# The causal depthwise convolution of gated DeltaNet moved from VectorE to TensorE as diagonal-weight matmuls

### What is the reference?

```python
def causal_depthwise_conv(u, w):
    k_width, channels = w.shape
    return lax.conv_general_dilated(
        u, w[:, None, :].astype(u.dtype), window_strides=(1,), padding=[(k_width - 1, 0)],
        dimension_numbers=('NWC', 'WIO', 'NWC'), feature_group_count=channels)
...
def gated_deltanet(q, k, v, z, b, a, conv_w, a_log, dt_bias, norm_w):
    ...
    qkv = jax.nn.silu(causal_depthwise_conv(jnp.concatenate([q, k, v], axis=-1), conv_w))
    q, k, v = jnp.split(qkv.astype(f32), 3, axis=-1)
    ...
    q = l2_normalize(heads(q)) * (HEAD_DIM ** -0.5)
    k = l2_normalize(heads(k))
    v = heads(v)
    ...
```

### What was edited?

The four taps of a component become four matmuls that add up in a PSUM bank: the moving operand is the copied tile, now bf16 and shifted by the tap, and the stationary operand a 128x128 diagonal matrix of that tap's weights, 12 of them built at the start of each head by VectorE and GpSimd. The copied tile has two buffers, and GpSimd copies the halo into the next one. Q, K and V have a bank each (0 to 2), z moves to banks 3 and 4, the sums of squares to banks 5 and 6, and Silu reads the convolution out of PSUM. Ln and Exp write tiles of their own.

```diff
@@ -896,11 +896,11 @@
     zs = sb('dzs', [128, NTL, 128], BF16)
     bg = sb('dbg', [128, NTL, 2], F32)
     sc = sb('dsc', [128, 12, NTL], F32)
-    rawb = [[sb('draw%d_%d' % (c, i), [128, 515], F32) for i in range(1)] * 2 for c in range(3)]
-    accs = [[sb('dacc%d_%d' % (c, i), [128, 512], F32) for i in range(1)] * 2 for c in range(3)]
+    rawb = [[sb('draw%d_%d' % (c, i), [128, 515], BF16) for i in range(2)] for c in range(3)]
+    dgw = sb('ddgw', [128, 3, 4, 128], BF16)
     qcs = [[sb('dqc%d_%d' % (c, i), [128, 512], BF16) for i in range(2)] for c in range(2)]
-    sqs = [[sb('dsq%d_%d' % (c, i), [128, 512], BF16) for i in range(1)] * 2 for c in range(2)]
-    rns = [accs[c] for c in range(2)]
+    sqs = [sb('dsq%d' % c, [128, 512], BF16) for c in range(2)]
+    rns = [sb('drn%d' % c, [128, 512], F32) for c in range(2)]
     f32p = [RR([sb('df%d_%d' % (g, i), [128, 128], F32) for i in range(4)], 'df%d' % g) for g in range(GRP)]
     b16p = [RR([sb('db%d_%d' % (g, i), [128, 128], BF16) for i in range(5)], 'db%d' % g) for g in range(GRP)]
     abp = [RR([sb('dab%d_%d' % (g, i), [128, 256], BF16) for i in range(3)], 'dab%d' % g) for g in range(GRP)]
...
@@ -1038,46 +1038,45 @@
         rW = ('wdn', 0)
         S.add('pool', lambda e, W=W, h=h: e.dma_start(out=W[:], in_=C.d_wdn[h], max_dma_last_dim=2056), writes=[rW], ndma=1, semkey=rW)
         for comp in range(3):
+            for k in range(4):
+                _ts(S, 'dve' if (comp + k) % 2 else 'pool', dgw[:, comp, k, :], C.ident_bf[:], cw[:, h, comp, k:k + 1], None, ALU.mult, None,
+                    ['ident', 'dcw'], [('ddgw', comp)])
             S.add('pool', lambda e, comp=comp: e.memset(rawb[comp][0][:, 0:3], 0.0), writes=[('draw', comp, 0, 'h')])
         for tg in range(T // 512):
             tk = slice(tg * 512, (tg + 1) * 512)
             p = tg % 2
             for comp in range(3):
-                bk = comp % 2
                 for c in range(8):
-                    _mm(S, banks[bk][:], W[:, c, comp * 128:(comp + 1) * 128], C.xT[:, c, tk], c == 0, c == 7, [rW, ('xT', c)], [('bank', bk)])
+                    _mm(S, banks[comp][:], W[:, c, comp * 128:(comp + 1) * 128], C.xT[:, c, tk], c == 0, c == 7, [rW, ('xT', c)], [('bank', comp)])
+            for comp in range(3):
                 RAW = rawb[comp][p]
-                rRAW = ('draw', comp, 0)
-                _act(S, RAW[:, 3:515], banks[bk][:], AF.Copy, [('bank', bk)], [rRAW + ('m',)])
-                AC, rAC = accs[comp][p], ('dacc', comp, 0)
-                rd = [rRAW + ('m',), rRAW + ('h',), 'dcw']
-                _ts(S, 'dve', AC[:], RAW[:, 0:512], cw[:, h, comp, 0:1], None, ALU.mult, None, rd, [rAC])
-                for k in range(1, 4):
-                    _stt(S, AC[:], RAW[:, k:k + 512], cw[:, h, comp, k:k + 1], AC[:], ALU.mult, ALU.add, rd + [rAC], [rAC])
+                _act(S, RAW[:, 3:515], banks[comp][:], AF.Copy, [('bank', comp)], [('draw', comp, p, 'm')])
                 if tg < 7:
-                    S.add('pool', lambda e, RAW=RAW: e.tensor_copy(out=RAW[:, 0:3], in_=RAW[:, 512:515]),
-                          reads=[rRAW + ('m',)], writes=[rRAW + ('h',)])
+                    S.add('pool', lambda e, comp=comp, p=p, RAW=RAW: e.tensor_copy(out=rawb[comp][1 - p][:, 0:3], in_=RAW[:, 512:515]),
+                          reads=[('draw', comp, p, 'm')], writes=[('draw', comp, 1 - p, 'h')])
+            for comp in range(3):
+                RAW = rawb[comp][p]
+                for k in range(4):
+                    _mm(S, banks[comp][:], dgw[:, comp, k, :], RAW[:, k:k + 512], k == 0, k == 3,
+                        [('ddgw', comp), ('draw', comp, p, 'm'), ('draw', comp, p, 'h')], [('bank', comp)])
             for t in range(tg * 4, tg * 4 + 4):
-                bk = 2 + (t % 2)
+                bk = 3 + (t % 2)
                 for c in range(8):
                     _mm(S, banks[bk][:, 0:130], C.xT[:, c, t * 128:(t + 1) * 128], W[:, c, 384:514], c == 0, c == 7, [rW, ('xT', c)], [('bank', bk)])
                 _act(S, zs[:, t, :], banks[bk][:, 0:128], AF.Silu, [('bank', bk)], [('dzs', t)])
                 _ts(S, 'dve', bg[:, t, :], banks[bk][:, 128:130], 1.0, None, ALU.mult, None, [('bank', bk)], [('dbg', t)])
-            _act(S, vcT[:, tk], accs[2][p][:], AF.Silu, [('dacc', 2, 0)], [('dvcT', tg)])
+            _act(S, vcT[:, tk], banks[2][:], AF.Silu, [('bank', 2)], [('dvcT', tg)])
             for comp in range(2):
-                _act(S, qcs[comp][p][:], accs[comp][p][:], AF.Silu, [('dacc', comp, 0)], [('dqc', comp, p)])
+                _act(S, qcs[comp][p][:], banks[comp][:], AF.Silu, [('bank', comp)], [('dqc', comp, p)])
             for comp in range(2):
-                QC, SQ = qcs[comp][p], sqs[comp][p]
-                _tt(S, 'pool', SQ[:], QC[:], QC[:], ALU.mult, [('dqc', comp, p)], [('dsq', comp, 0)])
-                _mm(S, banks[comp][:], C.ones_bf[:], SQ[:], True, True, [('dsq', comp, 0), 'ones'], [('bank', comp)])
+                _tt(S, 'pool', sqs[comp][:], qcs[comp][p][:], qcs[comp][p][:], ALU.mult, [('dqc', comp, p)], [('dsq', comp)])
+                _mm(S, banks[5 + comp][:], C.ones_bf[:], sqs[comp][:], True, True, [('dsq', comp), 'ones'], [('bank', 5 + comp)])
             for comp in range(2):
-                RN = rns[comp][p]
-                _act(S, RN[:], banks[comp][:], AF.Ln, [('bank', comp), 'eps'], [('dacc', comp, 0)], bias=C.eps[:, 1:2])
+                _act(S, rns[comp][:], banks[5 + comp][:], AF.Ln, [('bank', 5 + comp), 'eps'], [('drn', comp)], bias=C.eps[:, 1:2])
             for comp in range(2):
-                RN = rns[comp][p]
-                _act(S, RN[:], RN[:], AF.Exp, [('dacc', comp, 0)], [('dacc', comp, 0)], scale=-0.5, bias=(C.eps[:, 2:3] if comp == 0 else None))
+                _act(S, rns[comp][:], rns[comp][:], AF.Exp, [('drn', comp)], [('drn', comp)], scale=-0.5, bias=(C.eps[:, 2:3] if comp == 0 else None))
                 dst, rdst = (qnT, 'dqnT') if comp == 0 else (knT, 'dknT')
-                _tt(S, 'dve', dst[:, tk], qcs[comp][p][:], RN[:], ALU.mult, [('dqc', comp, p), ('dacc', comp, 0)], [(rdst, tg)])
+                _tt(S, 'dve', dst[:, tk], qcs[comp][p][:], rns[comp][:], ALU.mult, [('dqc', comp, p), ('drn', comp)], [(rdst, tg)])
         if DBG['stage'] < 2:
             continue
         allbg = [('dbg', t) for t in range(NTL)]
```

More of the change, by code:

```diff
@@ L832, in host_dn @@
     return m
-DBG = {'heads': NH, 'tiles': T // 128, 'stage': 9}
+DBG = {'heads': NH, 'tiles': T // 128, 'stage': 9, 'neumann': 5}
 def _interleave(gens, weights=None, offsets=None):
@@ L975, in prep @@
         Ak, rAk, Bk, rBk = A[:], rA, B, rB
-        for k in range(5):
+        for k in range(DBG['neumann']):
             b4 = gbank()
```

### Where does the old version spend its time?

The page is one execution under the profiler, slowest core; times in us unless marked ns, Lnnn a source line. Parts: engine busy times, 40 slices in busy tenths (PEclk is TensorE's granted clock), DMA queues, the critical chain, the costliest instruction groups (busy, mean ns, idle before and its releaser), DMA issues. The chain is left out here.

```text
span 4071.6 us, 50528 instructions; the slowest of 8 cores (4049.3 to 4071.6 us)
## 1 busy us (share of the span) xinstructions
PE 2655.9 (65%) x17366; PEld 1676.0 (41%) x17512; DVE 2053.2 (50%) x5939; ACT 1276.5 (31%) x3272; POOL 741.5 (18%) x1070
## 2 busy tenths in 40 slices
PE   0667676666556765676557754774664888888865
PEld 0444444434324432444234422442333555555543
DVE  1463645646445654565456655554553444444445
ACT  0242433424444444444444434442221000000011
POOL 2303011030013211221132202321332000000024
PEclk9878787887765556555665566555666999999987
DMA  7101001010100000000000000002113011111101
GB/s 105 50 1 50 1 22 29 1 32 1 16 0 1 1 11 0 1 1 11 0 1 1 8 4 0 1 1 53 31 31 68 10 27 32 32 32 32 32 31 52
DMA packets 38046, 82.91 MB, mean 20 GB/s; under 512 B 3472, under 2 KB 17296, under 8 KB 37792
## 3 DMA queue, kind: packets, MB, share of 16 engines
q0 software_dynamic: 21072, 43.24, 7.0%
q1 hardware_dynamic: 16720, 36.44, 2.7%
HBM read 114.51 MB, written 8.39 MB: 30 GB/s over the span
## 5 line engine op out<-in xcount | busy, mean ns | idle before, releaser
L770 ACT ACTIVATE PT<-bank 128x512 bf16<-128x512 f32 x544 | 293.0, 597 | 375.9 <-PE bank L757 375.8
L426 PE MATMUL bank<-wd,he 128*128 128x512 bf16 x960 | 238.8, 392 | 196.1 <-DVE he L416 196.1
L411 DVE TENSOR_TENSOR t<-bank,sg 128x512 f32<-128x512 f32 x128 | 88.6, 692 | 463.8 <-PE bank L402 463.7
L786 DVE SCALAR_TENSOR_TENSOR Oacc<-bank,msel,Oacc 128x129 f32<-128x129 f32 x840 | 260.6, 348 | 118.6 <-PE bank L757 96.7
L409 ACT ACTIVATE sg<-bank 128x512 f32<-128x512 f32 x128 | 76.5, 597 | 767.5 <-PE bank L402 574.5
L757 PE MATMUL bank<-mv,PT 128*128 128x129 bf16 x2176 | 229.5, 245 | 108.0 <-ACT PT L770 51.7
L757 PE MATMUL bank<-xT_sb,wdn 128*128 128x512 bf16 x764 | 244.5, 496 | 47.7 <-ACT dacc L770 31.5
L397 PE MATMUL bank<-hT,wg 128*128 128x256 bf16 x2048 | 247.6, 275 | 27.8 <-DMA wd<-w_d 27.8
L402 PE MATMUL bank<-hT,wu 128*128 128x256 bf16 x2048 | 245.1, 273 | 0.0
L757 PEld LDWEIGHTS bank<-mv,PT 128*128 128x128 bf16 x2176 | 158.8, 108 | 194.4 <-DVE Oacc L786 146.6
L397 PEld LDWEIGHTS bank<-hT,wg 128*128 128x128 bf16 x2048 | 202.1, 99 | 81.6 <-DMA wd<-w_d 28.1
(11 more groups left out here) (193 smaller groups left out, 5358.1 us busy)
## 6 DMA issues: line engine op xcount, KB each, us to landing
cos<-c_cos SPq DMA_DIRECT2D x32, 256.0 KB, 2.9
sin<-c_sin SPq DMA_DIRECT2D x32, 256.0 KB, 3.4
xT_sb<-xT POOLq DMA_DIRECT2D x8, 1024.0 KB, 43.1
xt<-x_own SPq DMA_DIRECT2D x16, 512.0 KB, 3.6
wg<-w_g POOLq DMA_DIRECT2D x8, 1024.0 KB, 10.3
wu<-w_u POOLq DMA_DIRECT2D x8, 1024.0 KB, 17.2
wd<-w_d POOLq DMA_DIRECT2D x8, 1024.0 KB, 21.4
out<-ysb SPq DMA_DIRECT2D x16, 512.0 KB, 2.6
```

The lines of the kernel that those rows point to most:

```text
L411: S.add('dve', lambda e, SG=SG, T1=T1: e.tensor_tensor(out=T1[:], in0=banks[5][:], in1=SG[:], op=ALU.mult), reads=[('bank', 5), ('sg', k % ...
L426: S.add('pe', lambda e, yb=yb, HE=HE, tl=tl, half=half, p=p, el=el, jc=jc, first=first, last=last: e.matmul(banks[yb][:], lhsT=HE[:, tl * ...
L770: return S.add('act', lambda e: e.activation(out=out, in_=in_, func=func, scale=scale, **kw), reads=reads, writes=writes)
L786: return S.add('dve', lambda e: e.scalar_tensor_tensor(out=out, in0=in0, scalar=scalar, in1=in1, op0=op0, op1=op1), reads=reads, writes=wr ...
```

### How long did it take before?

| | before |
|---|---|
| time, median of 2 runs | 4070.52 us (4068.13 to 4072.92) |
| profiled execution, its time | 4073.18 us |
| span of its slowest core | 4071.6 us |
| TensorE matmul busy | 2655.9 us (65%) |
| VectorE busy | 2053.2 us (50%) |
| ScalarE busy | 1276.5 us (31%) |
| GpSimd busy | 741.5 us (18%) |

### What happened to the run time?

The kernel now needs 3.8% less time.

The changed kernel took 3938.58 us in the median of 11 runs (3905.2 to 4018.09); the comparison with the kernel before gives a ratio of 0.9624, 95% interval 0.9592 to 0.9657, on 4071.05 us before (the median of 10 runs). The ratio puts the changed kernel at about 0.9624 x 4071 = 3918 us, so the gain is about 153 us. The profiled execution took 3911.03 us.

What follows compares the result with a forecast made beforehand. It took a chain through several engines, none full, to bound each 20.25 us group; 1.8 us from z plus 1.2 us from the sums, about 3.0 us over 32 groups, saved 97 us, giving 3968 us (3925 to 4020).

Steps and rivals of the forecast that it cites:

- The wait for b and g: DeltaNet projection, middle of z: TensorE's 4.13 us wait for evictions behind VectorE's convolution goes once the convolution leaves VectorE.
- the second half, 1.91 us: Second half of the z products: 1.91 us at clock 0.50 before, forecast to run back to back at 1.07 us.
- Twelve matmuls at 0.22 us: Convolution on TensorE: twelve 512-column matmuls per group, about 0.22 us each where the clock is high, costing about 2.6 us.
- The sums in banks of their own: After z: the next projection follows the second sum of squares rather than Ln, about 1.2 us earlier per group.
- The projection, left as it was: Q, K and V projection on TensorE, 7.92 us per group before; the forecast sum included no gain here.
- a little more if the clock holds better: Unsized extra gain beyond the 97 us, if fewer gaps let TensorE's clock hold better.
- The sum: Per-group gain: z ending 1.8 us earlier plus the next projection about 1.2 us earlier, together about 3.0 us.
- The clock staying low through the convolution: Slower case: clock stays 0.50, 36 matmuls about 0.43 us each, group some 23 us, kernel about 4160 us; slower 0.04.
- The building of the diagonal weights: Once per head: building these hides behind the weight load and the first projection, adding no time.
- the copy of V: After the projection: V's eviction hides behind the convolution of Q and K, adding no time.
- The gap with the squares: After z: TensorE's second gap, Silu then two squares on GpSimd, 2.04 us, stays.

### Why the direction was right and the size too small

The forecast was 3968 us (3925 to 4020) and the kernel took about 3918 us, from 4071 before. The main cause of the measured outcome is that TensorE no longer stands behind VectorE's convolution and behind Ln. With the VectorE convolution added back beside the new matmuls, and nothing else changed, the kernel took about 4019 us: about 100 of the 153 us won were gone. With the sums of squares put back into the projection's banks it took about 3959 us, 41 us more than the changed kernel. Both waits act twice, as idle time and as a lower clock afterwards: the granted clock over seven groups was 0.93 in the changed kernel, 0.78 with the first wait back and 0.84 with the second. About two thirds of the gain can be had without moving the convolution: the kernel before, with b and g evicted by ScalarE and the sums in banks of their own, took about 3972 us.

- **The wait for b and g, said to go with its 4.13 us.** Right. The z products with their waits fell from 7.34 to 2.26 us on average, 5.08 us. Per group this is more than 4.13, since the second half, 1.91 us at the clock of 0.50 that followed the wait, runs at full clock too; that part had been forecast.
- **Twelve matmuls at 0.22 us, 2.6 us per group.** Right as a duration (2.59 us). As a cost it is less: with the convolution left out a group took 14.47 instead of 14.87 us, 0.40 us less, because TensorE then waits in z for ScalarE, which is still at its table load, and its projection slows.
- **The sums in banks of their own, 1.2 us.** Right: from the end of z to the next projection it went from 5.36 to 3.86 us, 1.50 us, and putting them back cost 1.33 us there.
- **The projection, left as it was at 7.92 us in the sum, with "a little more if the clock holds better".** This is the step that failed: a term put at nothing. The 24 matmuls fell from 7.49 to 6.15 us on average, at a clock of 0.93 instead of 0.68, and to 5.18 us from start to start in the best groups. That is 1.34 us per group, 43 us over 32 groups, from work that the change does not touch. The forecast saw that the wait lowered the clock for z, and did not carry the same reading on to the next projection. The clock that TensorE is granted has two levels, 1.2 and 2.4 GHz; in the group that the forecast used, the projection ran at the lower, 0.43 us from one weight load to the next, and at the higher, 0.22 us, for its last eleven only. Within a projection no matmul waited for a copy out of its bank before the change, so the third bank is not the reason.
- **The rest of the shortfall.** The sum gave 3.0 us per group, and the seven groups of a head that run into a next one gave 5.31 each (7.34 - 2.26 - 2.59 + 1.50 + 1.34, but for rounding). The projection is 1.34 of the missing 2.3 us, the sums in banks of their own 0.3. The remaining 0.7 us or so are small errors: the forecast had convolution and z end 5.28 us after the projection (1137.92 to 1143.2) and they took 4.85; and the group of the forecast had 7.12 us of z with its waits (1137.92 to 1145.04) where the mean was 7.34. The last group of each head gave less than the others, about 3.6 us: on core 0 the four heads' projection stages lost 163 us, 28 x 5.31 = 149 of them in the 28 other groups.
- **The clock staying low through the convolution, as the way to a slower kernel.** It did not happen: the twelve matmuls took 2.59 us on average, 0.216 us each, as little as the projection's in its best groups.
- **The terms put at nothing that were right.** The building of the diagonal weights and the copy of V were said to hide: no convolution matmul waited (0.0 us of idle time ahead of all 384 on core 0). The gap with the squares was said to stay, and it did, with 2.60 us ahead of the first sum.

By the Trainium skill (TensorE: Matmul & The Clock Gate, section Part 1: The HAM clock gate), the throttled state is the default and activity releases it. The trace agrees in direction: with the wait added back and no matmul taken away the same matmuls were spread over a longer time, and the clock of the projection stage fell from 0.93 to 0.78.

What stays open is the rule by which the clock falls in some groups and not in others: in the changed kernel a projection of 5.34 us stands next to one of 7.03 us behind the same gaps ahead of the sums (2.60 and 0.61 us), and the slower one begins at the higher level (six weight loads in 1.25 us), falls to the lower for the next seven (0.43 us apart) in the middle of unbroken work, and comes back. So that gaps lower the clock is shown by the two waits put back; which of them lowers it when is not. Whether the added matmuls hold the clock apart from closing a gap was not separated, since leaving them out opened a wait of 1.57 us in z.

### What carries over to other kernels?

An engine that looks half idle can still hold TensorE through its program order: here a 0.16 us eviction stood behind 8 us of VectorE work, and TensorE waited 4.13 us for it. Before moving the work, try moving the eviction: with b and g evicted by ScalarE and the sums in banks of their own, the convolution still on VectorE, a group got 3.55 of the 5.31 us. When such a wait goes, price the next matmuls at the clock that they will then have, not at that of the trace before. And ask what would fill the time if the moved work were not there: 2.59 us of matmuls cost 0.40 us here, as ScalarE was not ready any earlier and the projection ran slower behind the new gap.

### What did the runs show of the hardware?

- The ScalarE table load between Ln or Exp and Silu took 1.28 us (mean of 65 loads on core 0), twice in a group, and with the convolution left out it sets when z can be emptied. The Trainium skill (ScalarE activation tables: per-element evaluation and per-set limits, section What a function is on this engine) gives one table load of 1283 ns between functions of different sets; the traces agree.
- The four taps read a bf16 tile at shifts of 0 to 3 elements, two of them odd, as the moving operand. The twelve matmuls took 2.59 us, 0.216 us each, as little as the projection's in its best groups (24 in 5.18 us).
- VectorE's taps were no quicker on bf16 input: with the VectorE convolution added back to the changed kernel, a tap read a bf16 tile, added to an f32 accumulator and took 752 ns in the median, the same as before on an f32 tile.
